# Modulation sums of the last layer moved beside the key and value products, smaller pieces between the matmul blocks, one weight sum of each block scheme on GpSimd

## The diff under test

The chunks of the third later layer (48 of the 144) are no longer part of the feed-forward units. They are loaded after the query weights, into six buffers in the arena and in the unused tails of the ring's slots, and DVE multiplies them beside the key and value products; TensorE adds them up within these products and turns them behind the last one. OPS_AT now gives 16 operations in place of 24 to each w1/w3 unit, and 14, 28, 28 in place of 22, 32, 32 to the w2 units; of these each w2 unit behind the first takes its share in ten pieces, before in four. The fourth weight sum (S4) of every unit is made by GpSimd. In the w1/w3 units sum_up stands ahead of the unit's first product, before it stood behind the second.

```diff
@@ -68,9 +68,13 @@
 UNITS_13, UNITS_2 = FT // 2, KT // 2
-OPS_AT = [16] + [24] * UNITS_13 + [22, 32, 32]
+OPS_AT = [16] + [16] * UNITS_13 + [14, 28, 28]
 N_CHUNKS = 8 * PAIRS_OF_LAYER * len(LATER)
 CHUNKS, SUMS = 4, 4
...
+N_EARLY = 8 * PAIRS_OF_LAYER * 2
+LATE_CHUNKS, PER_SLOT = 6, 8
+LATE_SECTION = 2 + UNITS_13 + UNITS_2
@@ -106,7 +110,8 @@
         taken += cost
-    return out
+    assert out[-1] <= UNITS_13 + UNITS_2
+    return out + [LATE_SECTION + (i - N_EARLY) // PER_SLOT for i in range(N_EARLY, N_CHUNKS)]
@@ -121,6 +126,7 @@
 LAYER_AT = [CHUNK_AT[8 * PAIRS_OF_LAYER * (of_ + 1) - 1] for of_ in range(len(LATER))]
+LATE_SUMS_AT = QUAD_AT[-3:]
 LAST_QUAD = [max(q for q, x in enumerate(LATER_QUADS) if x[0] == of_) for of_ in range(len(LATER))]
@@ -517,6 +524,22 @@
         later_rows = arena[:, 15360:15872]
+        tails = ring_t.rearrange("p (s n) -> p s n", s=RING)[:, :, 2048:2560]
+        late_chunk = [cut(arena, 12288 + 1024 * i, 2, 512) for i in range(3)]
+        late_chunk += [tails[:, 2 * i:2 * i + 2, :] for i in range(3)]
+        late_sums = [cut(spare, 1024 * i, 2, 512) for i in range(SUMS)]
...
+        def chunk_of(i):
...
+            if i < N_EARLY:
+                return chunk[i % CHUNKS].rearrange("p (h n) -> p h n", h=2)
+            return late_chunk[i % LATE_CHUNKS]
...
+        def sum_of_item(item):
+            if item < ITEMS_LATER.index((2 * PAIRS_OF_LAYER, 1)):
+                return sums[item % SUMS].rearrange("p (h n) -> p h n", h=2)
+            return late_sums[item % SUMS]
...
         ROWS_BANK, TURNED_BANK = 6, 7
@@ -646,11 +669,15 @@
                 b, layer = LATER[pair // PAIRS_OF_LAYER]
-                if i >= CHUNKS:
+                if CHUNKS <= i < N_EARLY:
                     sy.wait_ge(vec_done, at(VE, ("chunk", i - CHUNKS)))
+                if i >= N_EARLY + LATE_CHUNKS:
+                    sy.wait_ge(vec_done, at(VE, ("chunk", i - LATE_CHUNKS)))
                 src = w[("w_ada", "ada_w_2")[b]][layer].rearrange("(k p) n -> p k n", p=P)
                 n0 = 1024 * (pair % PAIRS_OF_LAYER)
-                sy.dma_start(chunk[i % CHUNKS], src[:, k, n0:n0 + 1024]).then_inc(chunk_full[i % CHUNKS], 16)
+                full_ = chunk_full[i % CHUNKS] if i < N_EARLY else late_full[i % LATE_CHUNKS]
+                sy.dma_start(chunk_of(i), src[:, k, n0:n0 + 1024].rearrange("p (h n) -> p h n", h=2)
+                             ).then_inc(full_, 16)
@@ -658,7 +685,15 @@
                     return -2
-                return UNITS_13 + (s - first["ffn2"]) // 2 if first["ffn2"] <= s < first["qkv"] else -1
+                if s < first["ffn2"]:
+                    return -1
+                if s < first["qkv"]:
+                    return UNITS_13 + (s - first["ffn2"]) // 2
+                return LATE_SECTION - 1 + s - first["qkv"] - 4
...
+            def freed_by(i):
...
+                return CHUNK_AT[i - (CHUNKS if i < N_EARLY else LATE_CHUNKS)]
@@ -699,7 +734,10 @@
-                while 0 < chunks_in < N_CHUNKS and CHUNK_AT[chunks_in - CHUNKS] - 1 <= section_of(s - RING):
+                while 0 < chunks_in < N_EARLY and freed_by(chunks_in) - 1 <= section_of(s - RING):
+                    chunk_in(chunks_in)
+                    chunks_in += 1
+                while s > first["qkv"] + RING and chunks_in < N_CHUNKS and freed_by(chunks_in) - 1 <= section_of(s - RING):
                     chunk_in(chunks_in)
@@ -707,8 +745,13 @@
                     sy.dma_start(late_consts, w["consts"][:, CO["dft_c"]:CO["turn"]]).then_inc(late_in, 16)
+                    assert chunks_in == N_EARLY
+                    for chunks_in in range(N_EARLY, N_EARLY + LATE_CHUNKS):
+                        chunk_in(chunks_in)
+                    chunks_in += 1
                     sy.dma_start(rb.rearrange("p h n -> p (h n)"), w["bias"]).then_inc(bias_in, 16)
                 if s == first["moe"]:
+                    assert chunks_in == N_CHUNKS
                     for old in range(s - RING, s):
@@ -1356,7 +1399,7 @@
                 if q == 3:
-                    pe.wait_ge(vec_done, at(VE, ("S4", s)))
+                    pe.wait_ge(pool_done, at(GP, ("S4", s)))
                     pe.wait_ge(vec_done, at(VE, ("C22", i, u)))
@@ -1368,11 +1411,10 @@
             for u in range(UNITS_13):
+                sum_up(u)
                 for q in (1, 2, 5, 6, 7, 4, 3):
...
                         part13(u, i, q)
-                    if q == 2:
-                        sum_up(u)
                     if q == 7:
@@ -1465,9 +1507,9 @@
                 pe.wait_ge(vec_done, at(VE, ("q1 raw", n)))
-            pe.wait_ge(vec_done, at(VE, ("later", 2)))
             product("k1", first["qkv"] + 4, 4, aT, slice(0, T), [1, 2],
-                    lambda j: pe.wait_ge(act_done, at(AC, ("k1", j))), of=2)
+                    lambda j: pe.wait_ge(act_done, at(AC, ("k1", j))), of=2,
+                    then=lambda j: sum_up(LATE_SUMS_AT[0]) if j == 6 else None)
             n = 0
@@ -1479,7 +1521,12 @@
                     i.then_inc(pe_done, did(PE, ("v1", n), *([("slot", s)] if c == 3 else [])))
+                    if n == 7:
+                        sum_up(LATE_SUMS_AT[1])
+                    if n == 13:
+                        sum_up(LATE_SUMS_AT[2])
                     n += 1
+            turn_later(LATE_SUMS_AT[2])
             pe.wait_ge(act_done, at(AC, ("v1", 15)))
@@ -2256,6 +2303,8 @@
                      bank[3 + n % 2][:, 0:256])
+                if n == 13:
+                    later_rows_out(LATE_SUMS_AT[2])
             def weights(u):
@@ -2473,8 +2522,20 @@
             sum_of_squares(1, slice(0, T))
+            for s in range(first["ffn"], first["ffn2"]):
+                v = quarters(s)
+                gp.wait_ge(vec_done, at(VE, ("S2", s)))
+                gp.wait_ge(pe_done, at(PE, ("part", 2, s)))
+                G.tensor_tensor(v[:, 4:8, 0, :], v[:, 4:8, 0, :], s_2[s % 2], ALU.subtract
+                                ).then_inc(pool_done, did(GP, ("S4", s)))
+            for s in range(first["ffn2"], first["qkv"], 2):
+                va, vb = quarters(s), quarters(s + 1)
+                gp.wait_ge(vec_done, at(VE, ("S2", s)))
+                gp.wait_ge(pe_done, at(PE, ("part", 2, s)))
+                G.tensor_tensor(vb[:, :, 0, :], vb[:, :, 0, :], va[:, :, 0, :], ALU.subtract
+                                ).then_inc(pool_done, did(GP, ("S4", s)))
             sum_of_squares(2, slice(0, T), ORDER_2)
-            gp.wait_ge(pe_done, at(PE, ("summed", len(LATER_QUADS) - 1)))
+            gp.wait_ge(pe_done, at(PE, ("summed", LAST_QUAD[1])))
             gp.wait_ge(vec_done, at(VE, ("gs", GS[2])))
@@ -2588,20 +2649,23 @@
                     b = LATER[pair // PAIRS_OF_LAYER][0]
-                    ve.wait_ge(chunk_full[i % CHUNKS], 16 * (i // CHUNKS + 1))
+                    if i < N_EARLY:
+                        ve.wait_ge(chunk_full[i % CHUNKS], 16 * (i // CHUNKS + 1))
+                    else:
+                        ve.wait_ge(late_full[i % LATE_CHUNKS], 16 * ((i - N_EARLY) // LATE_CHUNKS + 1))
                     for s in conditions(pair):
                         for half in range(2):
-                            cut_ = slice(512 * half, 512 * half + 512)
-                            dst = sums[ITEMS_LATER.index((pair, s)) % SUMS][:, cut_]
+                            dst = sum_of_item(ITEMS_LATER.index((pair, s)))[:, half, :]
+                            part = chunk_of(i)[:, half, :]
                             if k:
                                 ve.wait_ge(vec_done, now(VE) - 1)
-                                ins = V.scalar_tensor_tensor(dst, chunk[i % CHUNKS][:, cut_], csil[:, b, k, s:s + 1],
+                                ins = V.scalar_tensor_tensor(dst, part, csil[:, b, k, s:s + 1],
                                                              dst, ALU.mult, ALU.add)
...
                                     ve.wait_ge(pe_done, at(PE, ("summed", quad_of_item(item - SUMS))))
-                                ins = V.tensor_scalar(dst, chunk[i % CHUNKS][:, cut_], csil[:, b, k, s:s + 1], None,
+                                ins = V.tensor_scalar(dst, part, csil[:, b, k, s:s + 1], None,
                                                       ALU.mult)
@@ -3032,17 +3096,10 @@
                         ve.wait_ge(pe_done, at(PE, ("part", 6, s - 2)))
+                        ve.wait_ge(pool_done, at(GP, ("S4", s - 2)))
                     ve.wait_ge(vec_done, at(VE, ("S1", s)))
...
                                     ).then_inc(vec_done, did(VE, ("S2", s)))
-
-            def fourth_sum(u, i):
-
-                s = first["ffn"] + 2 * u + i
-                v = quarters(s)
-                ve.wait_ge(pe_done, at(PE, ("part", 2, s)))
-                V.tensor_tensor(v[:, 4:8, 0, :], v[:, 4:8, 0, :], s_2[s % 2], ALU.subtract
-                                ).then_inc(vec_done, did(VE, ("S4", s)))
@@ -3066,12 +3123,6 @@
```

(41 more changed lines are left out.)

## What the kernel has to compute

```python
def first_block(x, c, ctx, c_ctx, w_ada, b_ada, ...):
    h_ctx, h_lat = ctx, x
    c_lat_act, c_ctx_act = jax.nn.silu(c), jax.nn.silu(c_ctx)
    for i in range(DEPTH):
        m_lat = jnp.split((c_lat_act @ w_ada[i] + b_ada[i])[:, None, :], 6, axis=-1)
        m_ctx = jnp.split(c_ctx_act @ w_ada[i] + b_ada[i], 6, axis=-1)
        a_lat = _modulate(_rms_norm(h_lat, norm_mix[i]), m_lat[0], m_lat[1])
        a_ctx = _modulate(_rms_norm(h_ctx, norm_mix[i]), m_ctx[0], m_ctx[1])
        # i == 0: recurrent mixer; i == 1: neighbourhood attention on q, k, v = a @ na_w_qkv
        ...
        h_lat = h_lat + m_lat[2] * o_lat
        h_lat = h_lat + m_lat[5] * channel_mixer(_modulate(_rms_norm(h_lat, norm_ffn[i]), m_lat[3], m_lat[4]))
        ...
# channel_mixer of layer 0
def _swiglu(h, w1, w3, w2):
    return (jax.nn.silu(h @ w1) * (h @ w3)) @ w2
# second block: the same six vectors for each of two layers
def modulation(cond, w, b):
    return jnp.split(jax.nn.silu(cond) @ w + b, 6, axis=-1)
```

## The kernel as it stood

| what | value |
| --- | --- |
| time, median of 3 runs | 2937.36 us (2933.72 to 2937.67) |
| time of the profiled execution | 2940.91 us |
| its span in the profile | 2939.1 us |
| PE, DVE, ACT, POOL busy | 2819.7, 1313.9, 555.7, 84.4 us |

### One profiled run, no edit

How to read it: one execution, slowest core, us unless ns; L and a number is a source line. 1 busy time by engine, 2 the same in 40 slices (tenths; PEclk the granted TensorE clock), 3 DMA queues, 4 the chain that set the end, 5 groups by cost and what they waited for, 6 DMA issues and landing times.

```text
span 2939.1 us, 52035 instructions
## 1 busy us (share of the span) xinstructions
PE 2819.7 (96%) x22046; PEld 2030.3 (69%) x22046; DVE 1313.9 (45%) x2701; ACT 555.7 (19%) x1310; POOL 84.4 (3%) x91
## 2 busy tenths in 40 slices
PE   7999899999899988999899999999999999999998
PEld 4454699995678777756654555445558778878887
DVE  2567777775889787304420111101112355122621
ACT  2213333231211100214400000000002223011300
POOL 0000100001000000100100000000000010001000
PEclk9999899999999999999999999999999999999999
DMA  7232001003697887420399999999974335532452
GB/s 269 99 145 84 1 1 44 1 16 110 174 292 214 254 261 270 154 86 15 131 343 393 376 371 370 384 394 378 370 280 134 124 101 153 148 115 86 144 158 58
DMA packets 319386, 551.05 MB, mean 187 GB/s; under 512 B 14816, under 2 KB 241504, under 8 KB 315968
## 3 DMA queue, kind: packets, MB, share of 16 engines
q1 hardware_dynamic: 319168, 547.83, 53.3%
HBM read 546.73 MB, written 1.05 MB: 186 GB/s over the span
## 4 chain that ended last, share of the span: by engine, by line
PE 84%; DVE 7%; DMA 4%; ACT 2%; issue 2%; SPq 0%; DVEq 0%; ACTq 0%
PE bank L1643 15%; PE bank L833 8%; PE bank L1659 8%; PE bank L1842 8%; PE bank L1903 8%; PE bank L1116 6%; PE bank L1366 4%; PE bank L912 3%; DVE mix L2598 2%; DMA arena<-in_ada_w 2%; PE bank L1427 2%; PE bank L1479 2%; PE bank L1277 2%; PE bank L1100 1%; DMA arena<-in_w_ada 1%
## 5 line engine op out<-in xcount | busy, mean ns | idle before, releaser
L1643 PE MATMUL bank<-ring,arena 128*32 128x352 f32 x5376 | 402.1, 459 | 1.7 <-DVE small L3346 1.7
L1643 PEld LDWEIGHTS bank<-ring,arena 128*32 128x32 f32 x5376 | 179.4, 110 | 219.2 <-issue 195.0
L2005 ACT ACTIVATE arena<-bank 128x256 f32<-128x256 f32 (+3 forms) x351 | 131.9, 383 | 613.3 <-PE bank L1307 132.5
L1842 PE MATMUL bank<-a,ring 128*128 128x260 f32 x1024 | 226.4, 383 | 0.0
L1903 PE MATMUL bank<-arena,ring 128*128 128x256 f32 x1024 | 221.3, 379 | 0.0
L2598 DVE SCALAR_TENSOR_TENSOR mix<-arena,csil,mix 128x512 f32<-128x512 f32 x308 | 210.5, 750 | 21.7 <-DMA arena<-in_ada_w 16.4
L3413 DVE TENSOR_TENSOR arena<-arena,bank 128x352 f32<-128x352 f32 x48 | 25.0, 521 | 433.0 <-ACT arena L2309 433.0
L1842 PEld LDWEIGHTS bank<-a,ring 128*128 128x128 f32 x1024 | 194.1, 190 | 30.3 <-issue 0.8
L1659 PE MATMUL bank<-ring,arena 128*32 128x256 f32 x3840 | 213.3, 379 | 0.0
L1903 PEld LDWEIGHTS bank<-arena,ring 128*128 128x128 f32 x1024 | 194.6, 190 | 26.5
L833 PE MATMUL bank<-a,ring 128*128 128x256 f32 (+1 forms) x640 | 194.2, 464 | 0.0
(11 more groups left out here) (550 smaller groups left out, 3793.5 us busy)
## 6 DMA issues: line engine op xcount, KB each, us to landing
ring<-in_moe_w SPq DMA_DIRECT2D x224, 704.0 KB, 9.1
ring<-in_moe_w SPq DMA_DIRECT2D x160, 512.0 KB, 6.4
ring<-in_mlp_w SPq DMA_DIRECT2D x64, 1024.0 KB, 5.4
arena<-in_ada_w SPq DMA_DIRECT2D x96, 512.0 KB, 5.0
arena<-in_w_ada SPq DMA_DIRECT2D x48, 512.0 KB, 5.1
ring<-in_ffn_w SPq DMA_DIRECT2D x44, 512.0 KB, 7.2
arena<-in_moe_w SPq DMA_DIRECT2D x32, 704.0 KB, 10.0
h<-in_w_ada SPq DMA_DIRECT2D x8, 2048.0 KB, 7.9
```

The source lines that it names most:

```text
L1643: i = mm(b[32 * t:32 * t + 32, 0:PART], ac_[:, g, 32 * k:32 * k + 32], by_tile(ws[i_], t), start=(k == 0), stop=(k == KT - 1), skip_group_ ...
L1842: m = mm(bank[RAW_BANKS[j % len(RAW_BANKS)]][:, 0:TL + 4], ws[:, k, j % 2 * P:j % 2 * P + P], raw[:, k, :], start=(k == 0), stop=(k == KT ...
L2005: act(dst, src, ACT.Copy, scale=scale).then_inc(act_done, did(AC, name))
```

## Measured

Faster: a run takes 1.5% less time than it did.

The kernel after takes 2890.2 us (median of 4 runs, 2889.03 to 2892.89) against 2936.2 us before in the same comparison. The ratio is 0.9845, 95% interval 0.9828 to 0.9862: 46 us less. The profiled execution took 2889.22 us, with a span of 2887.4 us; the profiled one before took 2940.91 us, so the two profiles differ by 51.7 us, some 5 us more than the medians.

The account below looks back on a forecast made before the run. It took TensorE's waits for DVE in the feed-forward, and the clock lost behind them, as the winnable time: 2937.4 - 36 + 1 = 2902, stated as 2904 us, range 2893 to 2921.

Parts of the forecast that it names:

- TensorE waits some 32 us for DVE in this stretch: Feed-forward: TensorE waits 31.5 us for DVE in 15 waits; slower clock behind eight adds 14.2 us, some 46 us together.
- Only 36 of these 46 us would be won: Feed-forward: 36 of 46 us won; first unit of either part and a few w2 residual updates keep some waits.
- 1 us for the turn: Ahead of the attention's first maxima: turning the last rows and writing their columns adds about 1 us.
- The moved work is hidden behind the keys and values: Key and value products: 65 us of moved DVE work fits where DVE was busy 31.2 of 135 us, ending near 1320 us.
- GpSimd has time for the fourth weight sums: Feed-forward units: S4 on GpSimd, 1268 ns or about 3.5 us each, fits ahead of the product that reads it.
- DVE's load against the length of a unit: w1/w3 units: 23 us of DVE work falls by 6.7 to 16 us beside 24.5 us of matmuls, so waits should go.
- the way to end slower: Feed-forward: GpSimd sums contending with DVE gate products, 15 x 3.3 = 49 us lost, about 2951 us; slower: 0.04.

Follow-up runs that it names:

- the finer pieces alone: The kernel before with the modulation operations of the w2 units behind the first in ten pieces in place of four: 2927.8 us, ratio 0.9964.
- the short loads: The kernel before with every chunk load behind the first four cut to 64 of 1024 columns, later modulation values not real: 3017.9 us.
- the short operations: The kernel before, loads whole, half of the second model's two later layers' DVE operations 32 columns wide in place of 512: 2923.5 us, ratio 0.9956.

## Looking back

### Why the prediction came out too high

The kernel went from 2936.2 to 2890.2 us; the forecast was 2904 us, with a range from 2893 us up. The main cause of the 46 us is that the third layer's 96 modulation operations and 48 chunk loads left the feed-forward, so that TensorE no longer waits for DVE there. With this move alone, and the weight sums, the pieces and the order of the partition sums as before, the kernel took 2893.0 us (ratio 0.9848, 0.9831 to 0.9864), against 0.9845 with everything. There TensorE waited 2.1 us for DVE in the feed-forward, against 32.5 us before.

- **TensorE waits some 32 us for DVE in this stretch, and the clock that falls behind these waits costs another 14 us.** The size held. After, 1.5 us of waits are left of 32.5, and the granted clock of the feed-forward rose from 0.96 or 0.97 to 0.99 or 1.00. Before, eight groups of 22 to 66 matmul records behind a wait of 2.0 us or more each took some 1.7 to 1.8 us longer than the same records after, 48 of them 12.29 for 10.52 us: 14.0 us. Waits 31.0 us, clock 14 us and 3.6 us of moved sums make 48.6 of the 50.8 us that the stretch lost; the other 2.2 us lie in TensorE's busy time too, and were not traced. That every such wait has this price did not hold: the same wait near 773 us, 3.3 us long, was followed by 48 records in 12.29 us with the finer pieces alone, but in 10.65 us with the short loads and with the short operations.
- **Only 36 of these 46 us would be won.** This step failed. I kept back 10 us for the first unit of either part, where the sums of the activations stand, and for residual updates of the w2 units. But the first w1/w3 unit kept 1.1 us of 4.3, the first w2 unit nothing of its 3.3, and the updates 0.6 us. With the move alone, and the same sums of the activations in the same place, neither first unit waited for DVE at all. So those sums did not set the waits; the modulation products between them did. The 10 us are most of the 14 by which the forecast was too high; the rest is 1 us for the turn, 2 us from rounding 2902 up to 2904, and 1 us by which before was faster in the comparison.
- **The moved work is hidden behind the keys and values.** This held. DVE ended it at 1273 us, 20 us ahead of TensorE's last sum over it and 28 us ahead of the turn; TensorE paid 3.6 us there for sums that it had paid for in the feed-forward. The 1 us that I added at the start of attention did not show: from the first score product to the end it is 1586.0 us before and 1585.9 after.
- **GpSimd has time for the fourth weight sums, and that takes two more operations of each unit off DVE.** The first half held: 1320 ns each after, 3194 ns for the long ones, and TensorE waited for none of them. The second half failed, though the time doesn't show it. With these sums alone on GpSimd the kernel took 2937.5 us, ratio 0.9994 (0.9985 to 1.0004). DVE's operations with both inputs in SBUF that meet GpSimd's get longer, 677 instead of 419 ns on average for one form, and of the 21 us that had left DVE in the feed-forward some 19 came back in this way.
- **The reason as I put it, DVE's load against the length of a unit, was too coarse.** By that measure, 23 us of DVE work against 24.5 us of products in a w1/w3 unit, TensorE would not have waited before either. DVE runs in a fixed order, and a batch of modulation products stands ahead of the updates that TensorE waits for. A batch is as long as its operations and its waits for late chunks together. Three runs show it. With chunk loads cut to a sixteenth the feed-forward lost 23.4 us, at the same number of operations (one profiled execution of each). With 112 operations cut to 32 columns and all loads whole it lost 19.7 us, and the kernel took 2923.5 us for 2938.7. With neither less work nor fewer loads, but ten pieces instead of four in the w2 units behind the first, the kernel took 2927.8 us for 2939.2. The move of the layer relieves operations and loads at once.

One such batch before, from the timeline of the kernel before. It waits 5.56 us for its first chunk, needs another 6 us to get to the addition (line 3089) at 1017.47 us, and TensorE goes on at 1018.04 us after 4.12 us of idling:

```profile
1011.01 0.88 DVE L2604 TENSOR_SCALAR mix<-arena,csil 128x512 f32<-128x512 f32 x2 [5.56 <-DMA arena<-in_ada_w]
1012.29 4.06 DVE L2598 SCALAR_TENSOR_TENSOR mix<-arena,csil,mix 128x512 f32<-128x512 f32 x6 [0.40 <-DMA arena<-in_ada_w]
1016.27 1.29 DVE L3036 TENSOR_TENSOR spare<-ring 128x512 f32<-128x512 f32 x2
1017.47 0.42 DVE L3089 TENSOR_TENSOR arena<-bank,consts 128x256 f32<-128x256 f32 x1
...
1018.04 12.29 PE L1366 MATMUL bank<-a,ring 128*128 128x256 f32 x48 [4.12 <-DVE arena L3089]
```

What stays open: how the 47 us split between operations and loads can only be bounded. The two runs relieved other amounts than the change does, the short operations only from 850 us on, and their wins need not add up. Nor was the length of the pieces changed in the w1/w3 units, so there the part of the batch is read from the timeline and not from a run of its own. And why one wait of 3.3 us is followed by slower records and another is not was not followed.

### What to carry to other kernels

Work that is slipped in between the operations of a helper engine costs by the batch that stands ahead of what the critical engine waits for, its own waits for transfers included. So first look for another stretch where that engine and the DMA queues are free (here 46 us); if there is none, cut the batches, which here won 11 us and cost DVE no time. And if the waits you name are all of one kind and the work behind them leaves, count on all of them, and on the clock that the rows show behind them: keep back a share only for waits that you can tie to other work. Before you give a sum to GpSimd, look at what DVE does beside it.

### What the runs showed of the hardware

Here a DVE operation that met a GpSimd operation ended only behind it, if both of its inputs lay in SBUF. From the timeline of the kernel after, in the second w1/w3 unit:

```profile
779.33 0.42 DVE L3140 TENSOR_TENSOR consts<-bank,consts 128x256 f32<-128x256 f32 x1 [1.30 <-PE bank L1409]
779.44 1.27 POOL L2529 TENSOR_TENSOR ring<-ring,spare 128x512 f32<-128x512 f32 x1 [0.45 <-PE bank L1409]
779.67 1.32 DVE L3140 TENSOR_TENSOR arena<-arena,tmpB 128x256 f32<-128x256 f32 x1
780.92 0.41 DVE L3140 TENSOR_TENSOR arena<-arena,consts 128x256 f32<-128x256 f32 x1
```

The operation with a PSUM input takes 0.42 us while GpSimd works. The next, of the same size with both inputs in SBUF, takes 1.32 us and ends at 780.99, 0.28 us behind GpSimd's end at 780.71. The one behind it takes 0.41 us. The Trainium skill says on its page "SBUF — State Buffer", section "Who interferes with whom", that a DVE instruction with two SBUF inputs contends with a GpSimd instruction that reads SBUF, because its second input comes through the read interface that the two share. By the same section the shared pair of ports is an exclusive lock, and the order of issue decides who is blocked. The traces agree with the first: with the fourth weight sums alone on GpSimd, 677 against 419 ns on average for one form with two SBUF inputs, beside 416 ns for the form with a PSUM input. GpSimd's own sums were longer too in the kernel with more DVE work in this stretch, 1488 against 1320 ns on average. Their rows with those sums alone moved, and then in the kernel after:

```profile
L2480 POOL TENSOR_TENSOR ring<-ring,spare 128x512 f32<-128x512 f32 x22 | 32.6, 1488 | 257.9 <-PE bank L1366 157.6 <-DVE mix L2610 100.4
```

```profile
L2529 POOL TENSOR_TENSOR ring<-ring,spare 128x512 f32<-128x512 f32 x22 | 29.0, 1320 | 240.4 <-PE bank L1409 218.6 <-DVE arena L3140 21.5
```

The prediction had this only as the way to end slower, at 1 to 2 us in each unit. No product of TensorE waited for a GpSimd sum; what it cost was the DVE time that the move of these sums had freed.
